# GpSimd makes the weighted x of an SSD scan, with transposed states and the skip term on TensorE

**Profiler page.** One profiled execution on the slowest core, in us unless ns is written; L12 is line 12 of the kernel. 1 busy time (PEld: TensorE's weight loads), 2 busy tenths in 40 slices (PEclk: granted clock), 3 DMA queues, 4 the chain that ended last, 5 costly groups with the idle time before them and its releaser, 6 DMA issues.

```text
span 1696.4 us, 24627 instructions; the slowest of 8 cores (1682.1 to 1696.4 us)
## 1 busy us (share of the span) xinstructions
PE 1413.3 (83%) x8205; PEld 722.7 (43%) x8346; DVE 736.2 (43%) x1256; ACT 651.1 (38%) x1460; POOL 279.3 (16%) x250
## 2 busy tenths in 40 slices
PE   4689999999878666488789985697657999999996
PEld 4344444444344343344444443444433444444444
DVE  2511222112575575746665329724866321121124
ACT  3711111103665445426676145534554411111035
POOL 1011111110122323311111005302530010000000
PEclk9899999999999877689999996797677999999998
DMA  9956777891677622353334500020030353334513
GB/s 231 138 69 94 98 97 96 101 103 8 75 100 108 91 42 34 48 63 44 45 45 64 74 13 1 4 47 14 1 43 8 50 75 51 50 35 40 50 14 149
DMA packets 186689, 106.55 MB, mean 63 GB/s; under 512 B 77622, under 2 KB 183367, under 8 KB 186568
## 3 DMA queue, kind: packets, MB, share of 16 engines
q0 software_dynamic: 172320, 85.24, 40.7%
q1 hardware_dynamic: 14248, 19.73, 3.5%
HBM read 179.70 MB, written 10.49 MB: 112 GB/s over the span
## 4 chain that ended last, share of the span: by engine, by line
PE 66%; DVE 13%; issue 8%; ACT 5%; DMA 5%; SPq 1%; DVEq 1%; POOL 0%; ACTq 0%; another core or an unknown queue 0%; POOLq 0%
PE PS L484 59%; DVE SB L1343 2%; DVE SB L1380 2%; DMA SB<-ffn_w_in 2%; DVE SB L1398 2%; DMA SB<-xin 1%; DVE SB L1352 1%; PE PS L500 1%; DMA SB<-w_mod 1%; PE PS L806 1%; ACT SB L877 1%; DMA SB<-w_out 1%; DVE SB L1370 1%; DVE SB L1422 1%; DVE SB L1367 1%
## 5 line engine op out<-in xcount | busy, mean ns | idle before, releaser
L484 PE MATMUL PS<-SB 128*128 128x512 bf16 (+4 forms) x5833 | 1139.1, 351 | 56.6 <-DVE SB L1268 8.6
L484 PEld LDWEIGHTS PS<-SB 128*128 128x128 bf16 x5948 | 525.0, 99 | 645.1 <-issue 96.9
L1152 DVE TENSOR_TENSOR SB<-SB,PS 128x512 bf16<-128x512 f32 x132 | 90.5, 688 | 370.0 <-PE PS L484 361.6
L903 ACT ACTIVATE SB<-PS 128x512 f32<-128x512 f32 x132 | 78.5, 597 | 375.0 <-PE PS L484 374.9
L1145 DVE SCALAR_TENSOR_TENSOR SB<-PS,SB 128x512 f32<-128x512 f32 x96 | 71.7, 750 | 212.9 <-PE PS L484 212.9
L1005 ACT ACTIVATE SB<-PS,SB 128x128 f32<-128x128 f32 x384 | 108.9, 371 | 62.9 <-PE PS L748 45.7
L877 ACT ACTIVATE SB<-SB 128x512 bf16<-128x512 f32 x96 | 53.9, 619 | 169.3 <-DVE SB L1145 169.2
L1518 POOL DMA_DIRECT2D SB<-ffn_w_in x44 | 38.7, 885 | 410.3 <-PE PS L484 410.3
L1549 POOL TENSOR_TENSOR SB<-SB 128x512 f32<-128x512 f32 x44 | 59.2, 1367 | 173.1 <-ACT SB L1017 173.1
L792 PE MATMUL PS<-SB 128*128 128x64 bf16 x384 | 32.9, 218 | 55.2 <-DVE SB L1398 55.0
L1398 DVE TENSOR_TENSOR SB<-SB 128x512 bf16<-128x512 f32 x96 | 68.1, 721 | 21.4 <-ACT SB L1005 18.7
(11 more groups left out here) (148 smaller groups left out, 1246.8 us busy)
## 6 DMA issues: line engine op xcount, KB each, us to landing
SB<-ffn_w_in POOLq DMA_DIRECT2D x44, 512.0 KB, 8.3
SB<-w_mod POOLq DMA_DIRECT2D x18, 1024.0 KB, 15.5
SB<-ffn_w_out POOLq DMA_DIRECT2D x16, 704.0 KB, 7.7
SB<-w_in POOLq DMA_DIRECT2D x16, 512.0 KB, 9.2
SB<-w_in POOLq DMA_DIRECT2D x8, 1024.0 KB, 11.0
SB<-w_out POOLq DMA_DIRECT2D x8, 1024.0 KB, 9.7
SB<-xin SPq DMA_DIRECT2D x12, 512.0 KB, 19.7
SB<-w_in POOLq DMA_DIRECT2D x24, 256.0 KB, 6.0
```

The costliest lines, as they stand in the source:

```text
L484: ins = e.matmul(out, lhsT, rhs, start=(i == 0), stop=(i == last))
L903: e.activation(tmp[n % 3], banks.of("g", i, b, jj, t), AF.Silu).then_inc(*inc("sgt", i, b, jj, t))
L1152: e.tensor_tensor(actT[:, 2 * b + jj, t * 512:(t + 1) * 512], tmp[n % 3], banks.of("u", i, b, jj, t), ALU.mult).then_inc(*inc("actT", i, b ...
```

**Starting point.**

| | before |
|---|---|
| median of 3 runs | 1703.48 us (1700.49 to 1704.8) |
| the profiled execution's own time | 1698.09 us |
| its span, slowest core | 1696.4 us |
| TensorE busy, share of the span | 1413.3 us, 83% |
| VectorE busy | 736.2 us, 43% |
| ScalarE busy | 651.1 us, 38% |
| GpSimd busy | 279.3 us, 16% |
| granted TensorE clock, mean of the core | 0.907 |
| GpSimd, decay of a state, 128x512 f32 (L1549) | 44 of 1367 ns |
| GpSimd, skip term, 128x512 (L1554) | 24 of 1379 ns |
| VectorE, first small operation on the sums, 128x64 (L1324) | 4 of 221 ns |
| ScalarE, exponential of 128x128 (L1005) | 384 of 371 ns |
| unit loop of mix 0, groups 0 and 1 | about 574 to 628 and 652 to 709 us of the span |
| unit loop of mix 1, groups 0 and 1 | about 1001 to 1096 and 1160 to 1256 us of the span |
| VectorE busy / span, 1020 to 1050 | 27.21 of 30.00 us |
| granted clock there | 0.50 |

**Reference program.**

```python
def _ssd_scan(x, dt, a, bm, cm, h0):
    x = x.astype(f32).reshape(b, nc, CHUNK, h, p)
    dt = dt.astype(f32).reshape(b, nc, CHUNK, h)
    bm = bm.astype(f32).reshape(b, nc, CHUNK, h, n)
    cm = cm.astype(f32).reshape(b, nc, CHUNK, h, n)
    cum = jnp.cumsum(dt * a, axis=2)
    causal = jnp.tril(jnp.ones((CHUNK, CHUNK), bool))[None, None, :, :, None]
    seg = cum[:, :, :, None, :] - cum[:, :, None, :, :]
    decay_ts = jnp.exp(jnp.where(causal, seg, -jnp.inf))
    scores = jnp.einsum('bcthn,bcshn->bctsh', cm, bm) * decay_ts * dt[:, :, None, :, :]
    y_intra = jnp.einsum('bctsh,bcshp->bcthp', scores, x)
    w_end = jnp.exp(cum[:, :, -1:, :] - cum) * dt
    chunk_state = jnp.einsum('bcsh,bcshn,bcshp->bchpn', w_end, bm, x)
    chunk_decay = jnp.exp(cum[:, :, -1, :])

    def step(state, inp):
        st_c, dec_c = inp
        return state * dec_c[:, :, None, None] + st_c, state

    final, prev = lax.scan(step, h0.astype(f32), (chunk_state, chunk_decay))   # over the chunks
    y_inter = jnp.einsum('bcthn,bchpn->bcthp', cm, prev) * jnp.exp(cum)[..., None]
    return (y_intra + y_inter).reshape(b, l, h, p), final

# in _mixer
    y_f, ss_f = _ssd_scan(xs, dt_f, a_f, bm, cm, ssd_h0[:, 0])
    y_b, ss_b = _ssd_scan(flip(xs), flip(dt_b), a_b, flip(bm), flip(cm), ssd_h0[:, 1])
    y = y_f + flip(y_b) + xs.astype(f32) * lw['d_skip'].astype(f32)[:, None]
    y = _rmsnorm(y.reshape(b, l, SSD_INNER).astype(h.dtype) * jax.nn.silu(z), lw['ssd_norm_w'])
```

**Change tried.** The states are kept with head and column on partitions (two heads in 128) and state columns along the free axis, in four blocks. The product up to the chunk's end is made in that form, as four matmuls of 128 columns with x as the stationary side, and decay and addition become one VectorE operation for each block, with the decay as a scalar of the partition. What the output of a chunk needs, the other form, comes from four f32 transposes on TensorE in each step, which ScalarE stores. Loaded and final states need no transposes of their own; the load goes straight into the state, and the output leaves from it. A direction without a start state has neither transposes nor an output product in that chunk. The skip term becomes eight bf16 matmuls per chunk into `yin` (four blocks, twice for the high and the low part of the weights). GpSimd makes the weighted x in place of VectorE and has nothing else in the loop. The small sums of a group are computed before the last GLA part (group 0) or before the group's projection (group 1). The load of start states no longer waits for `cb`.

```diff
@@ -172,7 +172,7 @@
-            "sin": "Sinit", "rec": "Srec", "sout": "stg", "bb": "eL", "yin": "yadd", "byf": "t1", "byb": "t2",
+            "rec": "Srec", "str": "Sst", "bb": "eL", "yin": "yadd", "byf": "t1", "byb": "t2",
@@ -206,7 +206,7 @@
-        bcT = view(sb, arena0 + ARENA - BC_BYTES, 1104, F32)
+        bcT = view(sb, arena0 + ARENA - BC_BYTES, 1124, F32)
@@ -249,6 +249,9 @@
+        dskF = bcT[:, 1104:1112]
+        dskH = bcT[:, 1112:1116].bitcast(BF16)
+        dskL = bcT[:, 1116:1124]
@@ -345,13 +348,12 @@
-                MA.off = o_front if is2d else o_front + 8 * 1024
+                MA.off = o_front + 8 * 1024
...
-                self.T_t1 = [MA.take(512, F32) for _ in range(2)]
-                self.T_t2 = [MA.take(512, F32) for _ in range(2)]
...
-                self.T_sin = [self.T_t1[0], self.T_t1[1]]
+                self.T_t1 = MA.take(512, F32)
+                spare = MM if is2d else MA
+                self.T_t2 = spare.take(512, F32)
+                self.dskD = spare.take(2 * 4 * 128, BF16).rearrange("p (n j f) -> p n j f", n=2, j=4)
@@ -446,6 +448,10 @@
+
+            def carried(self, c):
+
+                return [d for d in (1, 0) if not self.first(d, c)]
@@ -678,9 +684,19 @@
+            def ssd_cum(M, g):
+                n8 = M.NCK * 8
+                for d in range(2):
+                    cl = slice(d * 16 + 8 * g, d * 16 + 8 * g + 8)
+                    bk = begin_front("cum", M.w, g, d)
+                    for k_, L_ in enumerate((TRIb[d], D2b[d], onesB)):
+                        ins = acc(f8(bk[:, k_ * n8:(k_ + 1) * n8]), [(L_, M.dtah[:, :, cl]), (L_, M.dtal[:, :, cl])])
+                    ins.then_inc(*inc("f_cum", M.w, g, d))
+
...
+                    ssd_cum(M, g)
@@ -707,29 +723,12 @@
-                n8 = NCK * 8
-                for d in range(2):
...
-                    ins.then_inc(*inc("f_cum", w, g, d))
...
-                for si, (cs, init, oidx) in enumerate(M.seqs):
-                    for d in range(2):
...
-                            ins.then_inc(*inc("f_sin", w, g, si, d))
@@ -751,39 +750,44 @@
-                    for d, kind in ((1, "byb"), (0, "byf")):
+                    for d in M.carried(c):
+                        kind = ("byf", "byb")[d]
...
+
+                def states_across(i):
+                    for si, d, c, on in M.steps(i):
+                        if i > 0:
+                            e.wait_ge(*at("Srec", w, g, si, d, i - 1))
+                        elif M.seqs[si][1] == "load":
+                            e.wait_ge(*at("ss_ld%d" % d, w, g))
+                        else:
+                            continue
+                        bk = begin("str", w, g, d, c, bank=next_misc())
+                        for q in range(4):
+                            ins = e.transpose(bk[:, q * 128:(q + 1) * 128], M.Ss[si][d][:, q * 128:(q + 1) * 128], identF)
+                        ins.then_inc(*inc("f_str", w, g, d, c))
...
-                            e.matmul(begin("rec", w, g, si, d, i, bank=next_misc()), M.B_tok[:, c, :], M.T_xw[si][d],
-                                     start=True, stop=True).then_inc(*inc("f_rec", w, g, si, d, i))
...
-                                ins.then_inc(*inc("f_sout", w, g, si, d))
+                            bk = begin("rec", w, g, si, d, i, bank=next_misc())
+                            for q in range(4):
+                                ins = e.matmul(bk[:, q * 128:(q + 1) * 128], M.T_xw[si][d][:, q * 128:(q + 1) * 128],
+                                               M.B_tok[:, c, :], start=True, stop=True)
+                            ins.then_inc(*inc("f_rec", w, g, si, d, i))
...
+                        states_across(ui)
...
-                    if ui == 5:
-                        states_out()
@@ -792,6 +796,13 @@
+                    if (d, half) == (0, 1):
+                        if c == 0:
+                            e.wait_ge(*at("dskD", w, g))
+                        for j in range(4):
+                            for n in range(2):
+                                ins = e.matmul(yin[:, j * 128:(j + 1) * 128], M.xcX[:, j, c * 128:(c + 1) * 128],
+                                               M.dskD[:, n, j, :], start=False, stop=False)
@@ -846,6 +857,8 @@
+                    if h == 4:
+                        ssd_cum(M, 0)
@@ -967,9 +980,22 @@
+            def ssd_cum(M, g):
+                n8 = M.NCK * 8
+                for d in range(2):
+                    bk = banks.of("cum", M.w, g, d)
+                    e.wait_ge(*at("ncum", M.w, g, d))
+                    e.activation(M.SM[:, d, 1], f8(bk[:, 0:n8]), AF.Exp)
+                    e.activation(M.SM[:, d, 2], f8(bk[:, n8:2 * n8]), AF.Exp).then_inc(*inc("wend", M.w, g, d))
+                    for r in range(2):
+                        ins = e.activation(M.SM[64 * r:64 * r + 64, d, 3, :, 0:4],
+                                           f8(bk[64 * r:64 * r + 64, 2 * n8:3 * n8])[:, :, r:8:2], AF.Exp)
+                    ins.then_inc(*inc("cumS", M.w, g, d))
+
...
+                    ssd_cum(M, g)
@@ -984,13 +1010,6 @@
-                n8 = NCK * 8
-                for d in range(2):
...
-                    e.activation(M.SM[:, d, 3], f8(bk[:, 2 * n8:3 * n8]), AF.Exp).then_inc(*inc("cumS", w, g, d))
@@ -1008,13 +1027,9 @@
-                        if i > 0:
-                            e.wait_ge(*at("Srec", w, g, si, d, i - 1))
...
-                        e.copy(M.Sstore[d][:, c, :], M.Ss[si][d]).then_inc(*inc("Sst", w, g, d, c))
+                        if i > 0 or M.seqs[si][1] == "load":
+                            e.wait_ge(*at("f_str", w, g, d, c))
+                            e.copy(M.Sstore[d][:, c, :], banks.of("str", w, g, d, c)).then_inc(*inc("Sst", w, g, d, c))
@@ -1299,9 +1316,21 @@
+            def ssd_cum(M, g):
+                n8 = M.NCK * 8
+                for d in range(2):
+                    cl = slice(d * 16 + 8 * g, d * 16 + 8 * g + 8)
+                    e.wait_ge(*at("f_cum", M.w, g, d))
+                    e.wait_ge(*at("lndt", M.w))
+                    e.scalar_tensor_tensor(M.SM[:, d, 0], f8(banks.of("cum", M.w, g, d)[:, 0:n8]), -1.0, M.dta[:, :, cl],
+                                           ALU.mult, ALU.add).then_inc(*inc("ncum", M.w, g, d))
+                    e.wait_ge(*at("wend", M.w, g, d))
+                    e.tensor_tensor(M.SM[:, d, 2], M.SM[:, d, 2], M.dt[:, :, cl], ALU.mult).then_inc(*inc("wdt", M.w, g, d))
+
...
+                    ssd_cum(M, g)
@@ -1316,76 +1345,58 @@
-                n8 = NCK * 8
-                for d in range(2):
...
-                    e.tensor_tensor(M.SM[:, d, 2], M.SM[:, d, 2], M.dt[:, :, cl], ALU.mult).then_inc(*inc("wdt", w, g, d))
+                e.tensor_tensor(M.dskD[:, 0], identB.unsqueeze(1).to_broadcast([128, 4, 128]),
+                                dskH[:, 4 * g:4 * g + 4].unsqueeze(2).to_broadcast([128, 4, 128]), ALU.mult)
+                e.tensor_tensor(M.dskD[:, 1], identB.unsqueeze(1).to_broadcast([128, 4, 128]),
+                                dskL[:, 4 * g:4 * g + 4].unsqueeze(2).to_broadcast([128, 4, 128]), ALU.mult) \
+                    .then_inc(*inc("dskD", w, g))
...
+                            if g > 0:
+                                e.wait_ge(*at("nss", w, g - 1, len(M.seqs) - 1, 1, 3))
...
-                        else:
-                            e.wait_ge(*at("f_sin", w, g, si, d))
...
-                                .then_inc(*inc("xw", w, g, si, d, i))
...
-                            S = M.Ss[si][d]
-                            e.wait_ge(*at("Sdec", w, g, si, d, i))
+                            if M.first(d, c):
+                                e.wait_ge(*at("Szero", w, g, si, d))
+                            else:
+                                e.wait_ge(*at("f_str", w, g, d, c))
...
-                            e.tensor_tensor(S, S, banks.of("rec", w, g, si, d, i), ALU.add) \
-                                .then_inc(*inc("Srec", w, g, si, d, i))
...
-                                e.tensor_copy(M.T_stg[si][d], banks.of("sout", w, g, si, d)).then_inc(*inc("stg", w, g, si, d))
+                            for q in range(4):
+                                S = M.Ss[si][d][:, q * 128:(q + 1) * 128]
+                                ins = e.scalar_tensor_tensor(S, S, M.SM[:, d, 3, c, q:q + 1],
+                                                             banks.of("rec", w, g, si, d, i)[:, q * 128:(q + 1) * 128],
+                                                             ALU.mult, ALU.add)
+                            ins.then_inc(*inc("Srec", w, g, si, d, i))
...
-                    t1, t2 = M.T_t1[c % 2], M.T_t2[c % 2]
-                    e.wait_ge(*at("f_byb", w, g, c))
...
-                    e.wait_ge(*at("t1", w, g, c))
+                    for d in M.carried(c):
+                        out, kind = ((M.T_t1, "byf"), (M.T_t2, "byb"))[d]
+                        if c > 0:
```

(93 more changed lines are left out.)

25 lines of the change are left out of this document (removed).

**Predicted.** VectorE was taken to carry most of the chain in the four SSD scans, TensorE working in bursts. Gains of 14, 11, 11 and 26 us sum to 62, less 10 given back: 1652 us, range 1632 to 1680.

**Effect.** The kernel now needs 4.0% less time.

| | before | after |
|---|---|---|
| median | 1701.99 us (1698.45 to 1704.8) | 1633.69 us (1632.09 to 1634.05, and one run at 1843.69) |
| ratio | | 0.9597, 95% interval 0.9571 to 0.9622 |
| span of the profiled execution | 1696.4 us | 1632.5 us |
| granted TensorE clock, mean of that core | 0.907 | 0.948 |

A forecast was written before the change was run, and what follows sets the result against it.

The forecast's parts named there:

- The start of the long sequence: Long sequence, CB products to first chunk-end product: sums and load come earlier, 7 us less per group, 14 for both.
- the round trip: Small sums before the second group's projection cost a trip between ScalarE and VectorE, part of the 10 us given back.
- The steps of the long sequence: Each step of the long sequence falls from 4.8 to 4.0 us; seven steps in two groups give 11 us.
- the transposes: One set of transposes, on which each step of the long sequence closes, was put at 1.09 us.
- The output of a chunk: Sum of the halves, 1.39 us beside GpSimd, loses 0.7 us in each of 16 chunks with GpSimd quiet: 11 us.
- The short sequences: Short sequences' loops: 9 us less per group up to the end product, 4 more after it, together 26 us.
- The head of the loop: Short sequences, from 575.38 to the end product: 20.9 us pass, about 12 needed, 9 less per group.
- the rest, 4 us per group: Short sequences: one direction carried per chunk afterwards, until ScalarE and a slow TensorE limit it, gains 4 us more per group.
- The give-back: 10 us returned: small sums before the second group's projection, and GpSimd's longer products slowing VectorE in the steps.

**Why the prediction was right in its direction and too small in its size.**

Forecast were 1652 us, with 1632 to 1680 as the range; measured were 1633.69 us, at the low end of it. The gain was forecast at 50 us net and came out at 68. The forecast had the four unit loops of the SSD part as the place of the gain, and there it was: they are 73.4 us shorter (62 were forecast), 38.6 in the long sequence (36 forecast) and 34.8 in the short ones (26 forecast).

**The main cause.** Before, GpSimd's decay of the states and its skip term ran beside VectorE's operations in these loops. VectorE's operations with both inputs in SBUF took twice their time (weighting 1371 ns, sum of the halves 1391 ns, against 681 and 685 ns without GpSimd's work), and VectorE carried the chain of waits. The kernel before, with nothing changed but GpSimd's three loop operations cut from 512 to 8 columns, took 1642.70 us, where the uncut one took 1696.04 us in the same comparison and 1702 in the others: 53 to 59 of the 68 us. Its loops were 55.7 us shorter, 35.7 of them in the long sequence, which is nearly all that the change won there, and 20.0 in the short ones. In a step of the long sequence the two weightings fell from 2.97 to 1.29 us and the step from 4.70 to 3.01, so it was the slowing and not a wait for GpSimd. The change gets the same by other means: the new form of the states takes the decay off GpSimd, the skip term goes to TensorE, and the product that GpSimd gets runs mostly beside VectorE operations that read one input from PSUM. These took 341 ns beside it and 342 ns away from it (128x128).

The Trainium skill, "SBUF — State Buffer", section "Who interferes with whom", says that VectorE with at most one SBUF input (outside its two-port modes) doesn't contend with GpSimd, and that with two SBUF inputs it contends with a GpSimd instruction that reads SBUF. The traces agree: 1371 against 681 ns for two SBUF inputs, 341 against 342 ns for one.

**The size of each part.** Undone alone on the changed kernel: the weighted product back on VectorE costs 22 us, the skip term back on GpSimd 17, the direction without a start state carried again about 11 (7 of them in the loops), the sums and loads late again 2, which is not clear of the noise. With all four undone the kernel took 1679.66 us, 16 us less than the kernel before in the same comparison and 22 less than in the others; that is what the form of the states is worth by itself. The sum is near 70 us; the parts hardly overlap.

**The start of the long sequence, forecast 14 us by earlier sums and loads: the step that failed.** The distance from the products C B to the chain's first product up to a chunk's end did fall, from 10.7 to 4.7 us in the first group, near the 7 us forecast for each. But with the sums and loads put back late it was 7.0 us, so only 2.3 of the 6.0 us came from them; by the order in the traces the rest came because no copy of the loaded states and no weighting by VectorE stands ahead of that product any more. And net they bring 2 us at most: with them late the loops are 6.5 us longer and all else is 3.6 us shorter, and by the medians of the eight cores it is 8.0 and 11.0 us, a loss. The prediction took what vanished from the chain as won, and had named the round trip, but put too little of it against this term.

**The steps of the long sequence, forecast 4.8 to 4.0 us each, 11 us in all: too small.** Measured were 4.70 and 3.37 us, 14 times 1.33 = 18.6 us. The chain of a step was the forecast one (transposes, end products, two sets of four VectorE operations, hand-overs). The term mis-sized was the transposes: 1.09 us, read from rows where the granted clock was at its lower level (0.50 to 0.51 of full speed, the level of 1.2 GHz). After, the granted clock in the steps was 1.00 (its upper level, 2.4 GHz), while TensorE was busy for 75% of the time and not 49%, and a set took 0.63 us on the chain. End products took 0.24 instead of 0.4 us. The estimate of 1.05 us for four small VectorE operations held: eight took 2.16 us. The forecast also read the 1.37 us of a weighting as VectorE's own time and moved it away; half of it was GpSimd's doing.

**The output of a chunk, forecast 0.7 us in each of 16, 11 us in all: right.** The sum of the halves went from 1.54 us on the chain to 0.69, and a late chunk's pace from 7.74 to 6.89 us. With the skip term back on GpSimd the pace was 7.74 us again and the two long loops were 11.1 us longer. That run also cost 5.8 us in the short sequences, which the forecast didn't count: 17 us in all. The eight narrow matmuls for the skip term did fit into TensorE's gaps: 15.5 us of matmuls more, without a longer pace. The start, the steps and the pace add up to more than the 38.6 us of the long loops, since not every chunk follows the pace of the late ones (the first three of the chain before stand 5.6 us apart).

**The short sequences, forecast 26 us: too small, measured 34.8** (15.1 and 19.7 us in the two loops). The head of the loop went as forecast, 12.0 us instead of 21.5 to the late end product, against a forecast gain of 9. What was sized too low is the rest, 4 us per group by the forecast, which took ScalarE and a TensorE at its lower clock as the next limit. But the direction without a start state alone is worth 2.9 and 5.4 us there, the skip term on TensorE 1.0 and 4.8, and the granted clock rose from 0.70 to 0.87 in the first of these loops.

**The give-back, forecast 10 us: near in sum by luck, and not in place.** Outside the loops the slowest core's span grew by 9.5 us; by the medians of the eight cores it grew by 14.5. The early sums explain 3.6 by the slowest cores of the run that put them back, 11.0 by the medians; the 4.6 us ahead of the first mixer are less than the scatter between cores. GpSimd's products did not slow VectorE in the steps as feared: its scores took 708 ns against 685 with GpSimd's work cut, as 79 of the 96 lay outside GpSimd's products.

**Left open.** What part of the gain is the higher granted clock by itself can't be told from these runs, since it rose wherever TensorE waited less. Whether the early sums and loads win anything at all stays open too.

**What to carry to other kernels.**

Before counting what an engine's operations cost, compare the same shape with and without GpSimd at work beside it: one shape at 1.4 us in one place and 0.68 in another is the sign. Put GpSimd's work where VectorE reads one of its inputs from PSUM (341 ns beside it, 342 away from it), and keep it away from VectorE's operations with two SBUF inputs. A quick way to price it is to cut GpSimd's operations to a few columns and leave all else: here that gave 53 to 59 of the 68 us before anything was redesigned.

What leaves the chain isn't yet won: small work that is hoisted out of a loop's start lands in another stage's order of work, so price it there too. And durations on TensorE that were read at the lower clock shrink when the change makes TensorE wait less.

**What the hardware showed that I had not expected.**

- VectorE's 512-column operation with two SBUF inputs took 1531 ns where it started beside GpSimd's products, and 682 ns where it started 0.2 to 0.5 us ahead of the first of them: 849 ns more, three quarters of the 1130 ns that one such product takes on average. The profile shows it as busy time, not as a wait. GpSimd can pay too: ten of its 44 products, all beside such operations of VectorE, took 1.10 to 1.74 us; the other 34, most of them beside none, took 1.04 us.
- Four f32 transposes of 128x128 took 1.09 us at the lower level of the clock and 0.63 us at the upper; moving the states across the partitions in each of the steps was cheap enough to pay for ending GpSimd's part in them.
- VectorE's busy time moved with the time of the kernel: 736.2, 716.3, 692.5, 685.9, 682.1, 672.5 and 672.1 us at 1702, 1680, 1656, 1651, 1643 to 1646, 1636 and 1634 us (and 684.8 at 1643 with GpSimd's operations cut on the kernel before). It did so although VectorE is busy for only 41 to 43% of the span, since in the four loops it was busy for 80% of the time before (253.4 of 315.2 us).
